# Early projections of two blocks from the scaled input alone, with the shift added later as a column per weight tile

### Which function is being tuned?

```python
def mixer_layer(x, c, conv_buf, ...):
    mod = jax.nn.silu(c) @ w_ada + b_ada                               # (B, 3D)
    shift, scale, gate = jnp.split(mod[:, None, :], 3, axis=-1)
    h = rms_norm(x, g_norm) * (1 + scale) + shift
    p = h @ w_in                                                       # (B, T, 3584)
    h_a, b_a, c_a, z_a, u_b, v_b, z_b = jnp.split(p, splits, axis=-1)  # 512 each
    s = c_a * h_a
    s_pad = jnp.concatenate([conv_buf.astype(s.dtype), s], axis=1)
    conv = conv_w[0] * s_pad[:, 0:t]
    for k in range(1, CONV_K):                                         # CONV_K = 3
        conv = conv + conv_w[k] * s_pad[:, k:k + t]
    y_a = b_a * conv * jax.nn.silu(z_a)
    v_n = layer_norm(v_b, g_v, b_v)
    y_b = u_b * chunk_spatial_mix(v_n, w_s, b_s) * jax.nn.silu(z_b)    # causal, chunks of 128
    y = jnp.concatenate([y_a, y_b], axis=-1) @ w_out
    return x + gate * y, new_buf, v_n
# then rms_norm(., g_final); D = 1024; x_prompt (8, 2048, 1024), x_sample (128, 4, 1024)
```

### Which lines change?

Ahead of the first projections only the scale half of wada is fetched, one k slice at a time, with k slice pairs of four projection weight tiles (NH is 4, was 7). The x tiles of the first two blocks are both loaded and transposed at the start. aH is hT times the scale, without the shift. Nine weight tiles (NS) of both blocks are projected from aH: seven of them k slice by k slice as the scale arrives, the others one after the other. The first eight of each block are copied from PSUM to SBUF (raw) by ScalarE (block 0) and VectorE (block 1). The shift's part of wada comes in between into the same buffers. When all of it is there, the shift, as two bf16 columns, goes through the same nine weight tiles; the two result columns are added into beta, which enters as a per-partition bias where the nine tiles are read. All other tiles are projected from hT with scale and shift. The convolutions of both blocks follow the beta column, in the order CONV. The bytes loaded are the same in all.

```diff
-NH = 7
+NH = 4
+NS = 9
...
+CONV = [(0, 0), (0, 2), (1, 0), (1, 2), (0, 1), (0, 3), (1, 1), (1, 3)]
+CONV += [(_b, _j) for _b in range(2, NB) for _j in range(4)]
+CONV_AT = {key: n + 1 for n, key in enumerate(CONV)}
...
+EARLY = [(1, 3), (0, 4), "s0", (1, 4), (0, 5), "s1", (1, 5), "s2", (0, 6), "s3", (1, 6), "s4", (0, 7), "s5", (1, 7), "s6",
+         (0, 8), "s7", (1, 8)]
+FIRST = [(0, 0), (0, 1), (0, 2), (0, 3), (1, 0), (1, 1), (1, 2)]
...
+    out = [("T", b, i) for b in range(2) for i in range(4)] + [("bs",), ("ada",)]
+    out += [("P",) + u for u in FIRST]
+    out += [("sh", int(u[1])) if isinstance(u, str) else ("P",) + u for u in EARLY]
+    out += [("beta",)]
+    out += [("P", b, m) for b in range(2) for m in range(NS, 12)] + [("P", 0, m) for m in range(12, 16)]
+    out += [("V", 0, i) for i in range(4)] + [("P", 1, m) for m in range(12, 16)] + [("bias2",)]
     for b in range(NB):
+        if b == 1:
+            out += [("V", 1, i) for i in range(4)] + [("gate", 0), ("gate", 1)]
...
+    aH = [nc.alloc_sbuf_tensor_at(f"aH{b}", [128, 8, 512], BF16, offset=win_off + 2048 * (16 - NH + 4 * b)) for b in range(2)]
+    raw_off = {(0, 0): wout_off, (1, 0): wout_off + 8192, (1, 1): mark + 16384}
+    raw = {}
+    for (b, j), off in raw_off.items():
+        for q in range(4):
+            raw[(b, 4 * j + q)] = nc.alloc_sbuf_tensor_at(f"raw{b}_{4 * j + q}", [128, 512], F32, offset=off + 2048 * q)
+    for q in range(4):
+        raw[(0, 4 + q)] = nc.alloc_sbuf_tensor_at(f"raw0_{4 + q}", [128, 512], F32,
+                                                  offset=(yT0_off if q < 2 else yT1_off) + 4096 + 2048 * (q % 2))
...
+        def piece(cols, k, value):
+            pe.wait_ge(S[f"l_ada{k}"], 16 * value)
+            for kk in range(8):
+                ins = pe.matmul(cols, lhsT=wada[:, k, kk, :], rhs=silucT[:, kk, :], start=(kk == 0), stop=(kk == 7))
+            return ins
+        def scale_piece(bk, k):
+            if k > 0:
+                pe.wait_ge(S["ada"], k)
+            piece(bk[:, 17 * k:17 * k + 17], k, 1).then_inc(S["scale"], 1)
+        def shift_piece(k):
+            bk, full = take(("sh", k))
+            piece(bk[:, 0:17], k, 2).then_inc(full, 1)
...
+        def project_early(b, m):
+            bk, full = take(("P", b, m))
+            if b == 0:
+                pe.wait_ge(S[f"l_win{m}"], 16)
+            for k in range(8):
+                ins = pe.matmul(bk[:, 0:512], lhsT=wsl(m, k), rhs=aH[b][:, k, :], start=(k == 0), stop=(k == 7))
+            ins.then_inc(full, 1)
...
-        for i in range(4):
-            transposes(0, i)
+        for b in range(2):
+            for i in range(4):
+                transposes(b, i)
...
-        modulation(0)
-        early = []
-        for m in range(NH):
-            early.append(take(("P", 0, m)))
-            if m in (0, 2, 4):
-                pe.wait_ge(S[f"l_wh{m // 2}"], 16)
-            project_part(early[m][0], m, 0, 4)
-        modulation(1)
+        scales, _ = take(("ada",))
+        first = [take(("P",) + u) for u in FIRST]
+        for k in range(9):
+            if k < 8:
+                scale_piece(scales, k)
+            if k == 0:
+                continue
+            if k % 2 == 1:
+                pe.wait_ge(S[f"l_wh{k // 2}"], 16)
+            for (bk, full), (b, m) in zip(first, FIRST):
+                if m == 0:
+                    pe.wait_ge(S[f"aH{b}"], k)
+                ins = pe.matmul(bk[:, :], lhsT=wsl(m, k - 1), rhs=aH[b][:, k - 1, :], start=(k == 1), stop=(k == 8))
+                if k == 8:
+                    ins.then_inc(full, 1)
+        project_early(1, 3)
+        shift_at = {n: int(u[1]) for n, u in enumerate(EARLY) if isinstance(u, str)}
+        for n, u in enumerate(EARLY):
+            if n in shift_at:
+                shift_piece(shift_at[n])
+            elif n > 0:
+                project_early(*u)
+        bk, full = take(("beta",))
+        pe.wait_ge(S["shb"], 2)
+        for m in range(NS):
+            for k in range(8):
+                ins = pe.matmul(bk[:, 2 * m:2 * m + 2], lhsT=wsl(m, k), rhs=shb[:, k, :], start=(k == 0), stop=(k == 7))
+        ins.then_inc(full, 1)
+        for b in range(2):
+            for m in range(NS, 12):
+                project(b, m)
+        for m in range(12, 16):
+            project(0, m)
...
+        def scaled(k):
+            act.wait_ge(S["ada"], k + 1)
+            act.activation(out=aH[1][:, k, :], in_=hT[1][:, k, :], func=AF.Copy, scale=aT[:, k, 0:1]).then_inc(S["aH1"], 1)
+        def shifted(k):
+            h = hT[1][:, k, :]
+            act.wait_ge(S["aH1"], k + 1)
+            act.wait_ge(S["sh"], k + 1)
+            act.activation(out=h, in_=h, func=AF.Identity, scale=aT[:, k, 0:1], bias=shT[:, k, 0:1]).then_inc(S["h1"], 1)
+        def keep(m):
+            bk, full, v = bank(("P", 0, m))
+            act.wait_ge(full, v)
+            act.copy(out=raw[(0, m)][:, :], in_=bk[:, :]).then_inc(S["raw0"], 1)
...
+                act.wait_ge(S["beta"], 2)
+                act.activation(out=t1, in_=src[:, 0:N[b]], func=AF.Identity, bias=bias).then_inc(S["t1"], 1)
...
+        for k in range(8):
+            scaled(k)
+        for m in range(4):
+            keep(m)
+        shifted_at = {4: (0,), 5: (1, 2), 6: (3, 4), 7: (5, 6, 7)}
+        for m in range(4, 8):
+            keep(m)
+            for k in shifted_at[m]:
+                shifted(k)
...
+        def scale_of(k):
+            dve.wait_ge(S["scale"], k + 1)
+            dve.tensor_scalar(out=aT[:, k, :], in0=scales[:, 17 * k:17 * k + 17], scalar1=gT[:, k:k + 1],
+                              scalar2=bg[:, k:k + 1], op0=ALU.mult, op1=ALU.add).then_inc(S["ada"], 1)
+            dve.wait_ge(S["ada"], k + 1)
+            dve.tensor_scalar(out=aH[0][:, k, :], in0=hT[0][:, k, :], scalar1=aT[:, k, 0:1], scalar2=None,
+                              op0=ALU.mult).then_inc(S["aH0"], 1)
+        def shift_of(k):
+            bk, full, v = bank(("sh", k))
             dve.wait_ge(full, v)
-            dve.scalar_tensor_tensor(out=aT[:, ks, :], in0=cols[:, 0:4, :], scalar=1.0,
-                                     in1=bc(badaT[:, 8 + 4 * hf:12 + 4 * hf]), op0=ALU.add,
-                                     op1=ALU.add).then_inc(S["ada"], 1)
-            dve.tensor_tensor(out=shT[:, ks, :], in0=cols[:, 4:8, :], in1=bc(badaT[:, 4 * hf:4 * hf + 4]),
-                              op=ALU.add).then_inc(S["ada"], 1)
-            dve.wait_ge(S["ada"], 3 * hf + 1)
-            dve.tensor_tensor(out=aT[:, ks, :], in0=aT[:, ks, :], in1=bc(gT[:, ks]), op=ALU.mult).then_inc(S["ada"], 1)
+            dve.tensor_scalar(out=shT[:, k, :], in0=bk[:, 0:17], scalar1=badaT[:, k:k + 1], scalar2=None,
+                              op0=ALU.add).then_inc(S["sh"], 1)
+        def shifted(k):
+            h = hT[0][:, k, :]
+            dve.wait_ge(S["aH0"], k + 1)
+            dve.wait_ge(S["sh"], k + 1)
+            dve.tensor_scalar(out=h, in0=h, scalar1=aT[:, k, 0:1], scalar2=shT[:, k, 0:1], op0=ALU.mult,
+                              op1=ALU.add).then_inc(S["h0"], 1)
+        def keep(m):
+            bk, full, v = bank(("P", 1, m))
+            dve.wait_ge(full, v)
+            dve.tensor_copy(out=raw[(1, m)][:, :], in_=bk[:, :]).then_inc(S["raw1"], 1)
...
+            if bias is None:
+                ins = dve.tensor_tensor(out=spad[j][:, 2:2 + np_], in0=src[:, 0:np_], in1=t1[:, 0:np_], op=ALU.mult)
+            else:
+                ins = dve.scalar_tensor_tensor(out=spad[j][:, 2:2 + np_], in0=src[:, 0:np_], scalar=bias,
+                                               in1=t1[:, 0:np_], op0=ALU.add, op1=ALU.mult)
...
+        for m in range(3):
+            keep(m)
+        for u in EARLY:
+            if isinstance(u, str):
+                shift_of(int(u[1]))
+                shifted(int(u[1]))
+            elif u[0] == 1 and u[1] < 8:
+                keep(u[1])
+        dve.wait_ge(S["sh"], 8)
+        dve.tensor_copy(out=shb[:, :, 0], in_=shT[:, :, 0]).then_inc(S["shb"], 1)
+        dve.wait_ge(S["shb"], 1)
+        dve.tensor_tensor(out=shb[:, :, 1], in0=shT[:, :, 0], in1=shb[:, :, 0], op=ALU.subtract).then_inc(S["shb"], 1)
+        bk, full, v = bank(("beta",))
+        dve.wait_ge(full, v)
+        dve.tensor_copy(out=beta2[:].rearrange("p m q -> p (m q)"), in_=bk[:, 0:2 * NS]).then_inc(S["beta"], 1)
+        dve.wait_ge(S["beta"], 1)
+        dve.tensor_tensor(out=beta[:], in0=beta2[:, :, 0], in1=beta2[:, :, 1], op=ALU.add).then_inc(S["beta"], 1)
+        dve.wait_ge(S["beta"], 2)
+        conv_s(*CONV[0])
+        for n in range(8):
+            if n < 7:
+                conv_s(*CONV[n + 1])
+            conv_tap(*CONV[n], 1)
+            conv_tap(*CONV[n], 0)
+            conv_b(*CONV[n])
+            if n == 6:
+                v_statistics(0, 0, range(4))
...
+        def load_scale(k):
```

(145 more changed lines are left out.)

332 lines of the change are left out of this document (139 added, 193 removed).

### Where does the old version spend its time?

How to read it: one execution, slowest core, us unless ns; L and a number is a source line. 1 busy time by engine, 2 the same in 40 slices (tenths; PEclk the granted TensorE clock), 3 DMA queues, 4 the chain that set the end, 5 groups by cost and what they waited for, 6 DMA issues and landing times.

```text
span 331.7 us, 5618 instructions; the slowest of 8 cores (328.5 to 331.7 us)
## 1 busy us (share of the span) xinstructions
PE 290.0 (87%) x1723; PEld 148.5 (45%) x1723; DVE 191.3 (58%) x355; ACT 114.8 (35%) x207; POOL 112.1 (34%) x165
## 2 busy tenths in 40 slices
PE   0345739999999999999999999999999999999970
PEld 0222324444444444444455454445555557776520
DVE  0361015545574554569878748558864566656985
ACT  2611023207563243406353145443217332232222
POOL 7494038114623531322225334222432112221211
PEclk9999958999999999999999999999999999999996
DMA  5999999999999994378144634212471101617333
GB/s 131 230 170 172 162 169 156 181 193 253 210 201 170 164 165 89 97 164 296 65 106 148 164 123 146 70 58 78 121 205 50 32 2 64 192 41 215 96 129 126
DMA packets 22994, 46.49 MB, mean 140 GB/s; under 512 B 10930, under 2 KB 11314, under 8 KB 21940
## 3 DMA queue, kind: packets, MB, share of 16 engines
q0 software_dynamic: 6624, 21.24, 35.7%
q1 hardware_dynamic: 16340, 24.89, 25.6%
HBM read 50.76 MB, written 8.85 MB: 180 GB/s over the span
## 4 chain that ended last, share of the span: by engine, by line
PE 61%; DMA 14%; DVE 10%; issue 7%; POOL 4%; ACT 2%; DVEq 1%; POOLq 0%; SPq 0%; ACTq 0%
PE pb L366 36%; DMA wada<-wada_l 11%; PE pb L379 7%; PE pb L415 6%; PE pb L416 6%; PE pb L373 3%; DMA xc<-x_p 2%; DVE ob L857 2%; DVE st L783 1%; PE pb L398 1%; PE pb L483 1%; DVE ob L837 1%; DMA y_p<-ob 1%; DVE tmp L761 1%; POOL stat L1034 1%
## 5 line engine op out<-in xcount | busy, mean ns | idle before, releaser
L366 PE MATMUL pb<-hT,win_bf 128*128 128x512 bf16 (+3 forms) x680 | 125.9, 342 | 0.5 <-DMA win_bf<-win_l 0.5
L366 PEld LDWEIGHTS pb<-hT,win_bf 128*128 128x128 bf16 x680 | 66.1, 98 | 56.6 <-issue 1.5
L415 PE MATMUL pb<-wout_bf,yT 128*128 128x512 bf16 (+1 forms) x128 | 48.6, 380 | 2.2 <-POOL yT L1060 1.3
L416 PE MATMUL pb<-wout_bf,yT 128*128 128x512 bf16 (+1 forms) x128 | 48.5, 379 | 0.0
L1054 POOL TENSOR_TENSOR yT<-tmp,tmp 128x512 bf16<-128x512 f32 (+3 forms) x20 | 23.5, 1176 | 59.8 <-DVE tmp L772 54.8
L761 DVE SCALAR_TENSOR_TENSOR tmp<-spad,pv,tmp 128x512 f32<-128x512 f32 (+2 forms) x40 | 26.8, 670 | 21.9 <-ACT tmp L539 15.3
L1060 POOL TENSOR_TENSOR yT<-tmp,tmp 128x512 bf16<-128x512 f32 (+3 forms) x20 | 21.9, 1098 | 49.4 <-DVE tmp L812 28.9
L366 PE MATMUL pb<-hT,wh 128*128 128x512 bf16 (+3 forms) x224 | 38.6, 333 | 0.0
L379 PE MATMUL pb<-wv_bf,hT 128*128 128x512 bf16 (+1 forms) x136 | 30.3, 379 | 0.0
L366 PEld LDWEIGHTS pb<-hT,wh 128*128 128x128 bf16 x224 | 21.7, 98 | 16.4 <-issue 0.4
L585 ACT ACTIVATE junk<-ob 128x1024 bf16<-128x1024 f32 (+1 forms) x16 | 16.8, 1052 | 34.6 <-DVE ob L845 34.6
(11 more groups left out here) (101 smaller groups left out, 312.2 us busy)
## 6 DMA issues: line engine op xcount, KB each, us to landing
y_p<-ob SPq DMA_DIRECT2D x15, 512.0 KB, 2.9
xc<-x_p SPq DMA_DIRECT2D x14, 512.0 KB, 7.3
wada<-wada_l POOLq DMA_DIRECT2D x6, 1024.0 KB, 33.1
xa<-x_p POOLq DMA_DIRECT2D x10, 512.0 KB, 32.3
win_bf<-win_l POOLq DMA_DIRECT2D x17, 256.0 KB, 39.6
xa<-x_p SPq DMA_DIRECT2D x8, 512.0 KB, 5.6
wout_bf<-wout_l POOLq DMA_DIRECT2D x2, 1024.0 KB, 57.6
wh<-winh_l POOLq DMA_DIRECT2D x4, 256.0 KB, 25.7
```

The costliest lines, as they stand in the source:

```text
L366: ins = pe.matmul(bk[:, 0:N[b]], lhsT=wsl(m, k), rhs=hT[b % 2][:, k, 0:N[b]], start=(k == 0), stop=(k == 7))
L415: ins0 = pe.matmul(b0[r, :], lhsT=lhsT, rhs=wout_bf[:, 0, k, :], start=(k == 0), stop=(k == 7))
L416: ins1 = pe.matmul(b1[r, :], lhsT=lhsT, rhs=wout_bf[:, 1, k, :], start=(k == 0), stop=(k == 7))
```

### What were the times without the change?

| What | Before |
|---|---|
| median of 3 runs | 333.5 us |
| the profiled execution's own time | 333.29 us |
| span of its slowest core (core 6) | 331.7 us |
| TensorE matmul busy | 290.0 us (87%) |
| VectorE busy | 191.3 us (58%) |
| ScalarE busy | 114.8 us (35%) |
| GpSimd busy | 112.1 us (34%) |
| mean granted TensorE clock, the eight cores | 0.971 to 0.976 |
| TensorE's waits for xn (L692), sum of 5 | 16.3 us |
| TensorE's waits for wada, sum of 2 | 7.9 us |

### What did the forecast say?

Bound taken: weights arriving at the start, then TensorE's remaining work. Start -17.5, early matmuls +6, shift +4.5, transposes -3, half clock -2.5 make -12.5 us; 2.5 given back leaves about 10: 323.5 us, range 317 to 331.

### Faster or slower?

New time over old: 1.0318, so slower.

The changed kernel takes 343.69 us (median of 4 runs, 342.31 to 344.9) against 333.62 us for the kernel before in the same session: 1.0318 times as long, 95% interval 1.0292 to 1.0345. It was forecast at 323.5 us.

The account below looks back on a forecast made before the run.

Parts of the forecast that it names:

- the allowance of 2.5 us for the wait at the shift column and for PSUM banks that are emptied late: Given back from the 12.5 us gain, since VectorE and ScalarE copy 16 tiles and start the convolutions late: 2.5 us.
- TensorE starts in earnest near 30 us instead of 47.5: Start of the kernel: the chain over eight x tiles becomes the limit and the steady start moves to 30, -17.5 us.
- The seven accumulations and the scale pieces need 14 us: First projections: seven accumulations at 208 ns a matmul and the scale pieces need 14 us, about what the arrival allows.
- The sum of the terms, 12.5 us ahead before anything is given back: Whole kernel: -17.5 start, +6 early matmuls, +4.5 shift pieces and column, -3 transposes, -2.5 half clock: -12.5 us.
- The half clock at the start goes and gives 2.5 us: At 45 to 50 us, clock 0.50, 28 matmuls took 8.67 us instead of 6; this goes, -2.5 us.
- The column costs little: Shift column: eight shift pieces and 72 small matmuls at 32 ns each add 4.5 us.
- The strongest way to the other side: After the shift column, about 65 us: late convolutions keep VectorE behind, TensorE waits over 12 us, 336 us; chance of slower 0.08.
- Behind the start only TensorE's remaining work counts: From the steady start on, TensorE is almost never idle, so that start plus its remaining work ends the program.

### Why was the prediction wrong?

The prediction said 10 us faster; the kernel is 10.1 us slower.

**The main cause.** TensorE was about 10 us ahead when the shift column was done. The order in which the change placed VectorE's and ScalarE's work behind it took this away at two places. The statistics of block 0's v stood behind a convolution product that needs a projection which TensorE makes only after the v tiles, so TensorE stood idle for 7.34 us. The scaling of block 1's v stood behind an x tile of block 2 that landed at 138.8 us. Four kernels show it. In all of them the x tiles of blocks 2 to 4 are copied instead of transposed, which by itself moved the time of the kernel before by less than 0.2%. With the orders of the change the kernel took 344.0 us, with the statistics one convolution earlier 340.0, with block 1's v taken from behind the x tile 337.7, with both 332.9. The instructions were the same, and VectorE was busy 50.4 us instead of 51.5 over the same stretch. So the two orders together are worth 11.1 us, and without them the kernel is 1.6 us below the one before instead of 9.5 above.

**The step that failed** is the allowance of 2.5 us for the wait at the shift column and for PSUM banks that are emptied late. It measured about 20 us on the slowest core: 9.4 us of waits for v, 3.7 us in a stall right behind the column, 0.5 us of other idle time, about 5 us of half clock behind these gaps, and some 2 us that belong to no single place. I had taken it that VectorE's and ScalarE's work fits beside TensorE's. It does fit. But a bank is free when its reader's turn comes, not when the reader has time: VectorE idled 4.0 us with the v tiles ready, since the instruction ahead of the statistics needed a later output of TensorE.

Point by point:

- *TensorE starts in earnest near 30 us instead of 47.5.* The number is right, 30.20 us, but partly by luck. The last four x tiles came about 1.9 us apart and not 2.5, so that all were transposed at 26.5 us. The next 3.7 us went to a small matmul of the bias and to the first scale pieces with the waits ahead of them (0.93 and 0.66 us), which the prediction did not name.
- *The seven accumulations and the scale pieces need 14 us.* Nearly: 15.3 us.
- *The sum of the terms, 12.5 us ahead before anything is given back.* It was about 10 us at 67.8. The scale pieces stand in no term, though seven of them, 0.20 us each, now come behind 30 us. The first fourteen projection matmuls took 4.8 us instead of 3.0. Against that the small matmuls took 25 ns each and not 32.
- *The half clock at the start goes and gives 2.5 us.* The granted clock from 28 us on is 1.00, but the first seven projection matmuls still took 3.15 us, twice their usual time, and no run shows why. Half clock then came back behind later gaps: the granted clock was 0.83 at 70 to 80 us and 0.69 at 110 to 120.
- *The column costs little.* Its own matmuls do, 72 in 1.8 us. What was missed is the stall right behind it, 1.2 to 3.7 us on the eight cores, on the slowest with half clock behind it. With the column left out and both orders mended the stall was gone on all eight cores, and 80 matmuls ran through in 17.4 us.
- *The strongest way to the other side: VectorE kept behind by the late start of the convolutions, TensorE waiting over 12 us on banks and v, 336 us.* The engine and the tile were right. The waits for v were 9.4 us, and their reason was another: not the amount of VectorE's work but its order, as the kernel with both orders mended shows. That a late start of the convolutions adds to it is not excluded, since it was never taken away alone. The half clock and the stall were in neither price.
- *Behind the start only TensorE's remaining work counts.* This was assumed from the kernel before, where TensorE is almost never idle. With both orders mended the kernel is only 1.6 us below the one before. On its slowest core the stall and the half clock behind it still cost 6 us. On the other seven cores, and on all eight once the column is left out, TensorE waits for gate weights, the last of which land between 126 and 131 us.

### What carries over to other kernels?

When an engine's work is put in another order, write down for each instruction it may stall on what the *other* engine does before producing it; a reader that waits for a later output while an earlier one lies ready holds that earlier bank, and both engines stop. A sum of busy times does not show this; the timeline does, as idle time of the reader right ahead of the instruction that the writer waits for. Count a gap in TensorE's work together with the half clock that can follow it: 16 matmuls took 5.4 us instead of 3.6 behind the gap of 7.3 us, and 1.2 to 2.4 us were lost so on every core, while behind a gap of 3.7 us one core lost 1.8 us and another nothing. And when work is brought forward, look at which loads further on were just in time before: an x tile whose load started 9.5 us earlier landed only 3.6 us earlier.

### What did the runs show of the hardware?

A burst of small matmuls was followed by a stall of TensorE that no semaphore explains. In the changed kernel 72 matmuls of two columns run in 1.8 us, then 12 of 512 columns, and then TensorE stops inside an accumulation, for 3.67 us on core 5. The DMA view of that core over 71.5 to 72 us (queue, packets, MB, share of 16 engines), with none of the instruction kind at 70 to 71.5 us, nor at 72 to 74.2:

```profile
q0 software_dynamic: 33, 0.06, 84.2%
q8 instruction: 1, 0.02, 11.5%
```

So a packet of instructions ran inside the stall, with the DMA engines filled by weight loads. On the other seven cores such a packet ran too, on some inside the stall and on some about 1 us ahead of it, and on all eight TensorE started again 1.9 to 2.7 us behind it. With the column left out the packet came at 68.0 to 68.5 us on the three cores looked at, and there was no stall. The Trainium skill (Runtime: NRT & Kernel Launch, Instruction fetch mechanics) says that instructions are refilled in blocks of 16 KiB, 256 of them, by DMA, and that the cost is mostly hidden. The page of the profile agrees on the size (15 packets, 0.25 MB); that the cost is hidden holds for the rest of this kernel, where no other gap without a releaser is over 0.5 us on this core, and perhaps not here. It fits that the column uses 144 instructions, 72 matmuls and their weight loads, in 1.8 us, while the next 68 full-width matmuls and their loads, 136, take 16.5 us. What is shown is that the stall goes with the column; that the fetch is its cause is argued. What TensorE waits for in the 2 us or so behind the packet stays open.
